# Two sets of V buffers beside the products, space found by moving tables, and sixteen more groups of V ahead of the end of the products

## What was changed

Beside the products the groups of V now take two sets of buffers in turn (before one), and after them five (before four). A second set of 16 KB a partition comes from the tables GBC (gains of the norms), GF (the last gains) and HA (the first half's residual rows), which lose places of their own. The gains are loaded where they are used, into places of the stage (GBP, GBN); the first half's rows are kept in memory and, when a block of results is closed, loaded with the last gains into a set of V buffers (new step "finish"; "close" is the old finish), so that a finish takes its turn among the sets. The list of steps changes: 46 groups of V instead of 30 are beside the products, act, weigh and turn of block 1 and the end of block 0 too; route parts of block 2 carry one group each, the first eight of block 3 one group and two rows, the rest two rows, and behind them the rows 292 to 385 follow without groups. The costs of a row and a group in the credit go from 1.0 and 2.0 to 0.9 and 1.8.

```diff
@@ -27,8 +27,9 @@
 NSLOT = 4
 PACE = {"conv": 1.0, "head": 1.15, "gb": 0.2, "wo": 1.8, "none": 0.0, "second": 0.8, "qp": 1.6}
 ROUTE_COST = 0.8
-ROW_COST = 1.0
-TOKENS_COST = 2.0
+ROW_COST = 0.9
+TOKENS_COST = 1.8
+BESIDE_TOKENS = 46
 STRIP = 32


@@ -50,7 +51,7 @@
     rows = [("row", m, None, ROW_COST) for m in range(512)]
     tokens = [("tokens", v, None, TOKENS_COST) for v in range(128)]
     act, weigh, turn = ([(kind, gb, None, 0.2) for gb in range(4)] for kind in ("act", "weigh", "turn"))
-    finish = [("finish", gb, None, 1.0) for gb in range(4)]
+    finish, close = ([(kind, gb, None, 0.5) for gb in range(4)] for kind in ("finish", "close"))

     def both(rows, tokens):

@@ -65,31 +66,22 @@
     n = len(route_parts(1))
     steps += rows[n:130] + [act[0]] + rows[130:132] + [weigh[0]] + rows[132:136] + [turn[0]]
     steps += both(rows[136:256], tokens[0:30])
+    steps += [act[1], tokens[30], finish[0], weigh[1], tokens[31], turn[1], close[0]] + tokens[32:BESIDE_TOKENS]
     beside = len(steps)
-    for n, part in enumerate(route_parts(2)):
-        steps.append(part)
-        if n < 2:
-            steps.append(tokens[30 + n])
-        if n == 2:
-            steps += [finish[0], act[1]]
-        if n == 3:
-            steps.append(weigh[1])
-        if n == 4:
-            steps.append(turn[1])
-        if n > 4:
-            steps.append(tokens[27 + n])
-    n = 27 + len(route_parts(2))
+    n = BESIDE_TOKENS
+    for part in route_parts(2):
+        steps += [part, tokens[n]]
+        n += 1
     for k, part in enumerate(route_parts(3)):
-        steps += [part] + rows[256 + 2 * k:258 + 2 * k]
-        if k % 2:
-            steps.append(tokens[n])
-            n += 1
+        steps += [part] + rows[256 + 2 * k:258 + 2 * k] + tokens[n:n + 1 if n < 64 else n]
+        n = min(n + 1, 64)
     m = 256 + 2 * len(route_parts(3))
-    steps += both(rows[m:m + 4 * (64 - n)], tokens[n:64]) + [finish[1]] + rows[m + 4 * (64 - n):386]
+    steps += both(rows[m:386], tokens[n:64]) + [finish[1], close[1]]
     for gb in (2, 3):
         r = min(128 * gb + 130, 512)
         steps += [act[gb]] + rows[r:r + 2] + [weigh[gb]] + rows[r + 2:r + 6] + [turn[gb]]
-        steps += both(rows[r + 6:min(r + 128, 512)], tokens[32 * gb:32 * gb + 32]) + [finish[gb]]
+        steps += both(rows[r + 6:min(r + 128, 512)], tokens[32 * gb:32 * gb + 28])
+        steps += [finish[gb]] + tokens[32 * gb + 28:32 * gb + 32] + [close[gb]]
     assert sorted(s[1] for s in steps if s[0] == "row") == list(range(512))
     assert [s[1] for s in steps if s[0] == "tokens"] == list(range(128))
     return steps, beside
@@ -97,15 +89,21 @@

 STEPS, BESIDE = expert_steps()
 ROUTED = {gb: STEPS.index(route_parts(gb)[-1]) for gb in range(4)}
-LATE_TOKENS = min(s[1] for s in STEPS[BESIDE:] if s[0] == "tokens")
-
-
-def set_of(v):
-
-    return 0 if v < LATE_TOKENS else (v - LATE_TOKENS) % 4
-
-
-SAME_SET = {v: max((w for w in range(v) if set_of(w) == set_of(v)), default=None) for v in range(128)}
+
+
+def sets_in_turn():
+
+
+    place, before, held, late = {}, {}, {}, 0
+    for i, (kind, n, _, _) in enumerate(STEPS):
+        if kind in ("tokens", "finish"):
+            q = len(place) % 2 if i < BESIDE else late % 5
+            late += i >= BESIDE
+            place[kind, n], before[kind, n], held[q] = q, held.get(q), (kind, n)
+    return place, before
+
+
+SET, SET_BEFORE = sets_in_turn()


 TOGETHER = {
@@ -304,16 +302,13 @@
         RS = put("RS", [128, 8])
-        GBC = put("GBC", [128, 1024])
-        GF = put("GF", [128, 1024])
         IO = put("IO", [128, 16])
         RP3 = put("RP3", [128, 3])
-        HA = put("HA", [128, 2, 1024])
         HNA = put("HNA", [128, 2, 1024])
-        US = put("US", [128, 2 * NSLOT, 1024])
+        US = put("US", [128, NSLOT + 8, 1024])
         IDX = put("IDX", [128, 2, 128], U32)
@@ -341,7 +336,7 @@
         ACC = [PS[:, a:a + 2, :].rearrange("p a b -> p (a b)") for a in (4, 6)]
-        SETS = [US[:, NSLOT:2 * NSLOT, :], RAW[:, 0:4, :], VC, VD]
+        SETS = [US[:, NSLOT:NSLOT + 4, :], US[:, NSLOT + 4:NSLOT + 8, :], RAW[:, 0:4, :], VC, VD]

@@ -383,6 +378,7 @@
         GB2 = fy.put("GB2", [128, 1024])
+        GBP = fy.put("GBP", [128, 1024])
         y2a = Area(r_area)
@@ -452,7 +449,7 @@
             if kind == "Q":
-                return [(128, result[n][:, b, :], (NM if n == 0 else 0) + 128 * b) for b in range(2)]
+                return [(128, HW[:, b, :], (NM if n == 0 else 0) + 128 * b) for b in range(2)]
             g = n // DEPTH if kind == "L" else n
@@ -489,6 +486,11 @@
             return BED[:, at:at + STRIP]
+
+        def ended(gb):
+
+            buffers = SETS[SET["finish", gb]]
+            return HW[:, gb % 2, :] if gb > 1 else buffers[:, 0, :], buffers[:, 1, :]

@@ -562,11 +564,12 @@
                 pe.wait_ge(*sig("bed_filled").at(gb, i // 4))
-                pe.wait_ge(*dma(f"v_in{set_of(v)}").at(v, 3))
+                q = SET["tokens", v]
+                pe.wait_ge(*dma(f"v_in{q}").at(v, 3))
                 for h in range(2):
                         t = mm(ACC[gb % 2][32 * c:32 * c + 32, 512 * h:512 * h + 512], weight_at(v, c),
-                               SETS[set_of(v)][:, c, 512 * h:512 * h + 512], start=i == 0, stop=i == 31)
+                               SETS[q][:, c, 512 * h:512 * h + 512], start=i == 0, stop=i == 31)
                 t.then_inc(*sig("tokens_summed").by(v))
@@ -940,8 +943,8 @@

-            def finish(gb):
-                hb, junk = result[gb // 2][:, gb % 2, :], normed[gb // 2][:, gb % 2, :]
+            def close(gb):
+                hb, junk = ended(gb)[0], normed[gb // 2][:, gb % 2, :]
                 act.wait_ge(*sig("acc_read").at(gb))
@@ -1365,10 +1368,11 @@

-            def finish(gb):
-                hb = result[gb // 2][:, gb % 2, :]
+            def close(gb):
+                hb, gains = ended(gb)
                 dve.wait_ge(*sig("tokens_summed").at(32 * gb + 31))
                 dve.wait_ge(*sig("hr_done").at(gb // 2, 3))
+                dve.wait_ge(*dma("end_in").at(gb, "gains"))
                 e.tensor_tensor(hb, hb, ACC[gb % 2], ALU.add).then_inc(*sig("acc_read").by(gb))
@@ -1376,8 +1380,7 @@
                 after_own()
-                dve.wait_ge(*dma("gf_in").at())
-                e.scalar_tensor_tensor(out=hb, in0=hb, scalar=SF[:, 1:2], in1=GF[:, :], op0=ALU.mult,
+                e.scalar_tensor_tensor(out=hb, in0=hb, scalar=SF[:, 1:2], in1=gains, op0=ALU.mult,
                                        op1=ALU.mult).then_inc(*sig("finished").by(gb))
@@ -1491,7 +1494,7 @@
                     if kind == "Q":
-                        dve.wait_ge(*dma("gbc_in").at("norm2", n))
+                        dve.wait_ge(*dma("gbn_in").at(n))
                         dve.wait_ge(*sig("mm_out").at(n, 3))
@@ -1736,7 +1739,7 @@
                         *sig("yl_done").by(p, j))
-                dve.wait_ge(*dma("gbc_in").at("post", p))
+                dve.wait_ge(*dma("gbp_in").at(p))
                 for n in range(4):
@@ -1745,13 +1748,13 @@
                                     PS[:, banks.of(sig("y2_done"), p, n), :].rearrange("p (b n) -> p b n", b=2),
-                                    GBC[:, cols].unsqueeze(1).broadcast_to([128, 2, 256]), ALU.mult).then_inc(
+                                    GBP[:, cols].unsqueeze(1).broadcast_to([128, 2, 256]), ALU.mult).then_inc(
                                         *sig("y2_done").by(p, n))
                         e.tensor_tensor(Y2M[:, cols], PS[0:NM, banks.of(sig("y2m_done"), p, n), 0:256],
-                                        GBC[0:NM, cols], ALU.mult).then_inc(*sig("y2m_done").by(p, n))
+                                        GBP[0:NM, cols], ALU.mult).then_inc(*sig("y2m_done").by(p, n))
                 dve.wait_ge(*sig("ssp_set").at())
@@ -1969,14 +1972,9 @@
                 gb, i = divmod(v, 32)
-                q = set_of(v)
+                q = SET["tokens", v]
                 pool.wait_ge(*sig("tile_set").at(gb))
-                if SAME_SET[v] is not None:
-                    pool.wait_ge(*sig("tokens_summed").at(SAME_SET[v]))
-                elif q == 1:
-                    pool.wait_ge(*sig("lo_done").at(2 * HALVES - 1))
-                elif q > 1:
-                    pool.wait_ge(*sig("mm_qp").at(1, 15))
+                set_free(pool, "tokens", v)
                 for c in range(4):
@@ -2018,8 +2016,14 @@
                     if kind == "finish":
+                        hb, gains = ended(gb)
+                        set_free(sp, "finish", gb)
+                        if gb < 2:
+                            go(hb, d["rows"][128 * gb:128 * gb + 128, :]).then_inc(*dma("end_in").by(gb, "rows"))
+                        go(gains, d["norm_f_g_2"].partition_broadcast(128)).then_inc(*dma("end_in").by(gb, "gains"))
+                    elif kind == "close":
                         sp.wait_ge(*sig("finished").at(gb))
```

(49 more changed lines are left out.)

## The computation

```python
h = first_block(x, meta, ...)                   # dense products, DEPTH = 2 layers
h = h + mixer(rms_norm(h, norm1_g)) @ w_out
xb = rms_norm(h, norm2_g)                       # per block of 128 tokens, 4 blocks:
q = (xb @ w_q).reshape(128, 8, 2, 128)
s = einsum('thpn...', q, sub_keys)              # product keys, top 16 of 128 twice,
best, expert = top16(s_top[0] + s_top[1])       # then the top 16 of 256: 8 x 16 experts a token
g = softmax(best)
act = gelu(einsum('td,thkd->thk', xb, u[expert]))        # 128 rows of peer_u for each token
h = h + einsum('thk,thkd->td', g * act, v[expert])       # 128 rows of peer_v for each token
out = rms_norm(h, norm_f_g)
```

## Where the time went without the edit

| | |
|---|---|
| time, median of 3 runs | 3542.47 us (3536.49 to 3546.79) |
| profiled execution | 3542.58 us, span 3541.3 us |
| PE busy | 2632.1 us, 74% |
| DVE busy | 2147.4 us, 61% |
| ACT busy | 1086.4 us, 31% |
| GpSimd busy | 1158.3 us, 33% |
| read from memory | 897.11 MB, 258 GB/s over the span |
| gathers | 1024, 536.94 MB |

### One profiled run, no edit

One profiled execution on the slowest core, in us unless ns is written; L12 is line 12 of the kernel. 1 busy time (PEld: TensorE's weight loads), 2 busy tenths in 40 slices (PEclk: granted clock), 3 DMA queues, 4 the chain that ended last, 5 costly groups with the idle time before them and its releaser, 6 DMA issues.

```text
span 3541.3 us, 46861 instructions
## 1 busy us (share of the span) xinstructions
PE 2632.1 (74%) x19064; PEld 2190.1 (62%) x19064; DVE 2147.4 (61%) x3916; ACT 1086.4 (31%) x1574; POOL 1158.3 (33%) x1028
## 2 busy tenths in 40 slices
PE   7999889999888867988879998888853232233354
PEld 7998789989877767878779877777740000000010
DVE  5554556545557799888777676658587545445300
ACT  4444445443442434343444333442320000000000
POOL 0000000000000001444334555334027776777675
PEclk9999989999999989999899999989875555565568
DMA  5554345545543436988789999778339998999898
GB/s 181 173 167 158 114 156 171 192 146 165 162 147 99 154 121 188 370 296 301 266 303 379 385 347 341 265 278 328 119 113 374 363 409 325 359 410 404 351 404 354
DMA packets 258054, 915.03 MB, mean 258 GB/s; under 512 B 31472, under 2 KB 33168, under 8 KB 257328
## 3 DMA queue, kind: packets, MB, share of 16 engines
q0 software_dynamic: 147456, 536.94, 39.8%
q1 hardware_dynamic: 110384, 375.10, 31.6%
HBM read 897.11 MB, written 14.81 MB: 258 GB/s over the span
## 4 chain that ended last, share of the span: by engine, by line
PE 46%; POOL 18%; DVE 17%; issue 8%; DMA 6%; ACT 4%; SPq 0%; DVEq 0%; ACTq 0%; POOLq 0%
PE PS L515 10%; PE PS L517 10%; PE PS L516 10%; POOL US L1966 8%; DMA US<-in_peer_u,IDX 4%; DVE WL L1311 3%; PE PS L534 3%; POOL US L1982 3%; PE PS L535 3%; PE PS L536 3%; POOL VC L1982 3%; POOL RAW L1982 3%; POOL VD L1982 3%; DVE US L1348 2%; PE PS L670 2%
## 5 line engine op out<-in xcount | busy, mean ns | idle before, releaser
L1966 POOL DMA_INDIRECT US<-in_peer_u,IDX x512 | 620.1, 1211 | 1967.8 <-DVE GW L1456 1311.8
L515 PE MATMUL PS<-XH,WH 128*128 128x256 f32 (+1 forms) x3136 | 908.8, 290 | 69.7 <-DVE WL L1311 39.2
L516 PE MATMUL PS<-XL,WH 128*128 128x256 f32 (+1 forms) x3136 | 899.2, 287 | 0.0
L517 PE MATMUL PS<-XH,WL 128*128 128x256 f32 (+1 forms) x3136 | 899.2, 287 | 0.0
L1311 DVE TENSOR_TENSOR WL<-RAW,WH 128x1024 fp32r<-128x1024 f32 x616 | 740.7, 1218 | 126.1 <-ACT WH L900 124.8
L900 ACT ACTIVATE WH<-RAW 128x1024 fp32r<-128x1024 f32 x616 | 640.2, 1051 | 428.2 <-PE PS L536 231.8
L515 PEld LDWEIGHTS PS<-XH,WH 128*128 128x128 f32 x3136 | 603.4, 192 | 105.2 <-issue 49.0
L517 PEld LDWEIGHTS PS<-XH,WL 128*128 128x128 f32 x3136 | 604.1, 193 | 0.0
L516 PEld LDWEIGHTS PS<-XL,WH 128*128 128x128 f32 x3136 | 602.5, 192 | 0.0
L1348 DVE CUSTOM_DVE_ANT_0 US<-US,HNB 128x1024 f32<-128x1024 f32 x256 | 312.3, 1225 | 299.1 <-DMA US<-in_peer_u,IDX 292.4
L1348 DVE CUSTOM_DVE_ANT_0 US<-US,HNA 128x1024 f32<-128x1024 f32 x256 | 309.8, 1219 | 61.6 <-DMA US<-in_peer_u,IDX 61.5
(11 more groups left out here) (284 smaller groups left out, 4398.4 us busy)
## 6 DMA issues: line engine op xcount, KB each, us to landing
RAW<-in_halves SPq DMA_DIRECT2D x616, 512.0 KB, 4.5
US<-in_peer_u,IDX POOLq DMA_INDIRECT x512, 6.8
HW<-in_x SPq DMA_DIRECT2D x8, 512.0 KB, 5.4
DT<-in_decay SPq DMA_DIRECT2D x16, 256.0 KB, 5.5
BV<-in_b_in SPq DMA_DIRECT2D x16, 256.0 KB, 7.2
values_seen<-VV SPq DMA_DIRECT2D x8, 512.0 KB, 2.7
rows<-HW SPq DMA_DIRECT2D x8, 512.0 KB, 2.7
HW<-rows SPq DMA_DIRECT2D x8, 512.0 KB, 4.6
```

Source lines behind the costliest of these rows:

```text
L515: mm(PS[:, i, 0:hi - lo], wh[:, k, cols], xh[:, k, lo:hi], start=k == 0, stop=False)
L516: mm(PS[:, i, 0:hi - lo], wh[:, k, cols], xl[:, k, lo:hi], start=False, stop=False)
L517: t = mm(PS[:, i, 0:hi - lo], wl[:, k, cols], xh[:, k, lo:hi], start=False, stop=k == nk - 1)
L1966: go(out=US[:, m % NSLOT, :], out_offset=None, in_=d["peer_u_2"], in_offset=bass.IndirectOffsetOnAxis(ap=IDX[:, gb % 2, n:n + 1], axis=0)) ...
```

## Expected

It took the DMA engines to bound the kernel where the products end and gathers go on alone; -82 - 31 + 30 + 15 - 18 + 25 = -61 gave 3542 - 61 = 3481 us, range 3435 to 3525.

## On the chip

Change in run time: +0.71%.

The changed kernel is slower: 3568.0 us median (3560.15 to 3574.91, 4 runs) against 3543.7 us, ratio 1.0071 with a 95% interval of 1.0044 to 1.0097. Forecast were 3481 us and a gain. The profiled execution of the changed kernel, from which all that follows is read, is the fastest of its four: 3560.15 us, 17.6 us above the profiled one of the kernel before, where the medians lie 24.3 us apart.

A forecast was written before the change was run, and what follows sets the result against it.

The forecast's parts named there:

- The second set removes PE's waits for V, 18 us: Beside the products: a second set of V buffers ends PE's waits for V there, -18 us.
- Weights and splits late, +25 us: In the products: denser steps and fuller DMA make weights and their splits late, +25 us, called a guess.
- PE's share, +15 us: Beside the products: PE gets 16 x 8 more matmuls of 0.12 us each, +15 us.
- 82 us from the end: Behind the products, taken as DMA-bound: 64 gathers of 1.29 us move beside the products, -82 us.
- The give-back for 72 such rows: Rows gathered with no group among them: 72 more, 1.92 us each against 1.29; two thirds of 45 taken, +30 us.
- 31 us by fetching groups during the routing: Routing of block 2, DMA at 0.55: block 1's earlier turn lets some 6 more V groups be fetched, -31 us.
- Reloads and tables, 0 us: Reloads of gains and rows: off the path, so they cost 0.

## Looking back

### Why the prediction was wrong

The changed kernel took 3568.0 us against 3543.7 (ratio 1.0071, 1.0044 to 1.0097); forecast were 3481 us. **Main cause:** the list of steps puts 14 groups of V among the products with no row gathers between them. PE executes in order, only two sets of buffers exist there, and one lap of a set (four issues, landing, matmuls) took 14.5 us on average, so a group came each 7.3 us; PE stood 42.1 us waiting for V (2403 to 2619 us) where it had not waited before. Together with the matmuls of the 16 moved groups (32 us) and later weights this made the products 69 us longer, more than the 63 us that were won behind them up to the dot product of row 383. With 32 groups beside the products in place of 46, nothing else changed, the last weight split, which ends the products, came 62 us sooner and the kernel took 3545.9 us, 22 us less.

Summed up by place: for the products the forecast was +22 us (matmuls +15, waits for V -18, weights late +25) and the traces show +69; for all that follows it was -83 us (-82, -31, +30) and the traces show -51.5 (-62.8 and +11.3). That is +17.5 us for the two profiled executions, where the medians lie 24.3 us apart.

- **"The second set removes PE's waits for V, 18 us": the step that failed.** They rose, from 18.1 to 49.7 us (1500 to 2550 us). The forecast took a wait seen in a stretch with four row gathers between two groups and let it vanish with a second set. That failed twice. With the list of before on the new buffers the waits stayed at 17.4 us; and in the stretch where no rows lie between, 42.1 us of waits came up that the trace of the kernel before doesn't have. The longest of them, 19.7 us, is at the first group of block 1: it stands right behind the turn that makes its indices, and its set was held by block 0's result until that was stored, 9 us after the turn. With the end of block 0 moved behind the products this wait was 10.6 us. With the same 14 groups at half the pace, and the same number of bytes, waits of PE there fell to two, 28.9 us, and the time to 3552.4 us.
- **"Weights and splits late, +25 us" was a guess; about 12 us came.** Up to weight split 576 of 616 the products were 9.2 us later. Five more groups had been multiplied by then, 6 us of PE's busy time, and PE's waits for V were 10.5 us less; but its waits for weights not yet split by DVE had grown from 60.7 to 72.8 us, with 21 more rows done. Whether the DMA engines or the rows' dot products on DVE made them late isn't shown.
- **PE's share, +15 us, was half of what it is.** I counted 8 matmuls a group by the code; the profile counts 16 instructions (2048 for 128 groups), which keep PE busy 9.62 / 80 = 0.12 us each. 16 groups are 16 x 16 x 0.12 = 31 us; PE's busy time for V up to the last split rose from 64.59 to 96.81 us.
- **"82 us from the end" assumed that the end stays bound by DMA.** Moving groups away from row gathers unbinds it: rows with no groups between them came at 1.93 us each (rows 319 to 351), with a DMA share of 0.82 and 270 GB/s, because four buffers allow four gathers per round trip: landing 5.9 to 6.3 us, dot product 1.23 us and issue 0.26 us in the chain of waits, 7.6 us for four. The give-back for 72 such rows was set at 30 us by discounting a row of the profile (13 gathers in 25 us, 1.92 us) for a disturbance that wasn't there; undiscounted it was 45. Eight buffers for 94 such rows took 45 us off the kernel (3522.8 us, ratio 0.9939 to the kernel before), at 1.40 us a row; that both are 45 is chance, the sums being different ones. The Trainium skill ("DMA: Bandwidth & Descriptors", section "Anatomy of one DMA — SWDGE (gpsimd) path") fits a transfer issued from GpSimd as 2.0 us plus bytes / 436e3, which for 0.524 MB gives an estimate of 3.2 us; the traces show 5.9 to 6.3 us with others in flight, and the measured figure is the one that four buffers have to cover.
- **"31 us by fetching groups during the routing" came out as about 11.** In the first 115.6 us behind the products both kernels get to row 271, and by then the changed one has fetched 18 of the groups that stand behind the products in place of 11, seven more, about as had been counted (6). But the next 32 rows, with ten more parts of the routing, shrank only from 94.8 to 83.7 us when those groups were gone from among them. DVE is what is left there: busy 72 us in either kernel, while the DMA share fell from 0.94 to 0.68. Before (2712 to 2807 us), then changed (2781 to 2865 us):

```profile
2712.00:2807.00 95.00, 28.25 (x128) 4.96 (x128) 72.33 (x147) 0.66 (x3) 73.78 (x64) 0.57 0.94 345
```

```profile
2781.00:2865.00 84.00, 3.65 (x16) 0.60 (x16) 72.21 (x147) 0.31 (x1) 45.95 (x33) 0.50 0.68 218
```

- **"Reloads and tables, 0 us" was right.** With the list and costs of before on the new buffers the kernel took 3543.4 us against 3543.2, ratio 1.0001 (0.9988 to 1.0015).
- **What stays open.** From row 383 to the end the changed kernel took 11.3 us more; with the old list on the new buffers that leg took 532.8 us against 531.2 before, with 32 groups beside the products 541.0 us. So it goes with the order of the last steps (in block 2 four groups stand behind the last rows in place of two; that this is what costs is my reading), but no run changed that order alone. Nor did any run give the 14 groups a third set, so that two sets are too few is read from the waits and from the slower pace, and not tested by itself.

With the eight buffers, the slower pace and block 0's end behind the products, the changed kernel took 3498.5 us, ratio 0.9885 (0.9866 to 0.9904): the idea of moving groups into the products does pay once those three costs are taken out. That this lies in the forecast's range says nothing for the forecast, which had none of the three in it.

### What to carry to other kernels

Before moving work from a stage bound by bandwidth to a stage bound by an engine that executes in order, count the round trip of its buffers and the pace at which the engine will ask: bytes that fit on average still stop it if fewer buffers are in flight than the pace needs (here two sets, a lap of 14.5 us, and 42.1 us of waits). Then look at what the moved work leaves behind: a mixed stretch that filled the DMA engines can turn into one that is bound by the number of buffers of the remaining kind, and idle buffers of the moved kind can be lent to it. When a row of the profile shows a rate, take it as it stands, and count instructions by the profile and not by the source.

### What the runs showed of the hardware

- A matmul of 128x512 in f32 with 32 columns of weights is two instructions in the profile. Each takes 592 ns at the full granted clock, but those of the four column groups overlap, so one adds 0.12 us to PE's busy time (9.62 us for 80; at a granted clock of 0.50, 18.21 us for 80, 0.23 us) and a group of V keeps PE for 1.92 us (3.64 us).
- A gather of 128 rows of 4 KB lands 5.9 to 6.3 us after its issue with three others in flight; four buffers reach 270 GB/s, eight reach 385 GB/s (2900 to 2950 us), and the rows then come at 1.40 us (rows 319 to 351), with GpSimd's issuing as 84.4% of the chain of waits (2900 to 2912 us) and a DMA share of 1.00.
